# Feed-forward token chunks of 512, 512 and 128 columns in place of three of 384

**Profiler page.** One profiled execution on the slowest core, in us unless ns is written; L12 is line 12 of the kernel. 1 busy time (PEld: TensorE's weight loads), 2 busy tenths in 40 slices (PEclk: granted clock), 3 DMA queues, 4 the chain that ended last, 5 costly groups with the idle time before them and its releaser, 6 DMA issues. The chain is left out here.

```text
span 2886.9 us, 38111 instructions
## 1 busy us (share of the span) xinstructions
PE 2714.9 (94%) x15412; PEld 2441.3 (85%) x15412; DVE 1381.5 (48%) x2539; ACT 673.3 (23%) x1228; POOL 155.3 (5%) x116
## 2 busy tenths in 40 slices
PE   6999999999998999976988989989799999999998
PEld 6999999999997799975777766667799999999997
DVE  5333333333335598986777723333333333333335
ACT  4101111111022323133666532221211111111112
POOL 0000000000001021831000000000000000000000
PEclk9999999999998999998999989999899999999999
DMA  4111111111003121213000335540211111111101
GB/s 150 54 44 44 44 44 44 44 33 39 22 17 107 48 94 63 79 48 119 30 23 30 110 104 178 178 161 1 88 44 44 44 44 44 44 44 44 44 7 66
DMA packets 117273, 180.97 MB, mean 63 GB/s; under 512 B 11424, under 2 KB 75048, under 8 KB 117168
## 3 DMA queue, kind: packets, MB, share of 16 engines
q1 hardware_dynamic: 113520, 165.35, 17.3%
q0 software_dynamic: 3648, 14.16, 1.4%
HBM read 155.73 MB, written 31.11 MB: 65 GB/s over the span
## 5 line engine op out<-in xcount | busy, mean ns | idle before, releaser
L347 DVE TENSOR_TENSOR f_silu<-f_silu,f_pgu 128x384 f32<-128x384 f32 x132 | 73.2, 554 | 802.2 <-ACT f_silu L287 802.2
L185 PE MATMUL f_pgu<-r_T_hi,f_gh 128*128 128x384 f32 x1056 | 359.7, 341 | 15.8 <-DVE f_gl L331 9.6
L186 PE MATMUL f_pgu<-r_T_lo,f_gh 128*128 128x384 f32 x1056 | 358.7, 340 | 0.0
L187 PE MATMUL f_pgu<-r_T_hi,f_gl 128*128 128x384 f32 x1056 | 358.7, 340 | 0.0
L185 PE MATMUL f_pgu<-r_T_hi,f_uh 128*128 128x384 f32 x1056 | 357.9, 339 | 0.0
L186 PE MATMUL f_pgu<-r_T_lo,f_uh 128*128 128x384 f32 x1056 | 357.6, 339 | 0.0
L187 PE MATMUL f_pgu<-r_T_hi,f_ul 128*128 128x384 f32 x1056 | 357.6, 339 | 0.0
L368 DVE SCALAR_TENSOR_TENSOR r_x<-f_pyx,r_x 128x512 f32<-128x512 f32 x396 | 267.1, 689 | 181.3 <-PE f_pyx L187 178.9
L185 PE MATMUL f_pyx<-f_dh,f_h_hi 128*128 128x512 f32 x792 | 309.4, 391 | 0.3 <-DVE r_x L368 0.3
L186 PE MATMUL f_pyx<-f_dl,f_h_hi 128*128 128x512 f32 x792 | 308.8, 390 | 0.0
L187 PE MATMUL f_pyx<-f_dh,f_h_lo 128*128 128x512 f32 x792 | 308.2, 389 | 0.0
(11 more groups left out here) (228 smaller groups left out, 4533.2 us busy)
## 6 DMA issues: line engine op xcount, KB each, us to landing
f_raw_d<-in_ffn_w_down SPq DMA_DIRECT2D x22, 1024.0 KB, 4.9
f_raw_g<-in_ffn_w_gate SPq DMA_DIRECT2D x20, 1024.0 KB, 5.4
f_raw_u<-in_ffn_w_up SPq DMA_DIRECT2D x20, 1024.0 KB, 7.9
proj<-w_stage POOLq DMA_DIRECT2D x12, 1152.0 KB, 5.6
i_raw<-in_w_in SPq DMA_DIRECT2D x12, 1024.0 KB, 5.1
t_rows<-proj SPq DMA_DIRECT2D x32, 256.0 KB, 3.0
t_kc<-in_cache_a_k SPq DMA_DIRECT2D x8, 1024.0 KB, 7.5
t_vc<-in_cache_a_v SPq DMA_DIRECT2D x8, 1024.0 KB, 5.3
```

The lines of the kernel that those rows point to most:

```text
L185: pe.matmul(out, a[0], b[0], start=first, stop=False)
L186: pe.matmul(out, a[0], b[1], start=False, stop=False)
L187: return pe.matmul(out, a[1], b[0], start=False, stop=last)
L347: dve.tensor_tensor(silu[:, k % 2, :], silu[:, k % 2, :], pu[k % 2][:, 0:CW], ALU.mult).then_inc(s_free, 1)
```

**Starting point.**

| what | value |
|---|---|
| time, median of 3 | 2889.68 us |
| span of the profiled execution | 2886.9 us |
| TensorE (PE) busy | 2714.9 us, 94% |
| weight loads (PEld) busy | 2441.3 us, 85% |
| VectorE (DVE) busy | 1381.5 us, 48% |
| ScalarE (ACT) busy | 673.3 us, 23% |
| 250 to 850 us (inner steps of the first feed-forward phase) | PE busy 600.00 of 600.00 us, granted clock 1.00, DVE 215.92, ACT 66.64 |
| 2050 to 2800 us (inner steps of the second) | PE busy 750.00 of 750.00 us, granted clock 1.00, DVE 277.32, ACT 98.09 |

**Computes.**

```python
D_MODEL = 1024
D_FF = 2816

def _swiglu(h, wg, wu, wd):
    return (jax.nn.silu(h @ wg) * (h @ wu)) @ wd

def _macaron_ffn(x, g, wg, wu, wd):
    return x + 0.5 * _swiglu(_rmsnorm(x, g), wg, wu, wd)
...
    yp = _macaron_ffn(yp, ffn1_norm[l], ffn1_w_gate[l], ffn1_w_up[l], ffn1_w_down[l])
...
    yp = _macaron_ffn(yp, ffn2_norm[l], ffn2_w_gate[l], ffn2_w_up[l], ffn2_w_down[l])
```

**Patch.** The chunks of a slice become the row tiles 0 to 3, 4 to 7 and 8, so 512, 512 and 128 token columns; the silu buffer grows from 384 to 512 columns. All that is counted by chunk (waits of the down product, of the input norm, of `x` loads) follows the new edges. In the first phase, 7 steps of the norm's transposes stand ahead of the first chunk in place of 6, and the rest are placed in the first two chunks anew.

```diff
+TILES_TO = [4, 8, NT]
+CW = 4 * P
+
+def chunk_cols(c):
+    return slice((TILES_TO[c - 1] if c else 0) * P, TILES_TO[c] * P)
+
+def chunk_width(c):
+    return chunk_cols(c).stop - chunk_cols(c).start
...
-                load_x(sp, s_x, 0, CH + 2)
+                load_x(sp, s_x, 0, CH + 3)
...
-                act.activation(silu[:, k % 2, :], pg[k % 2][:, 0:CW], ACT.Silu).then_inc(s_silu, 1)
+                act.activation(silu[:, k % 2, 0:chunk_width(c)], pg[k % 2][:, 0:chunk_width(c)], ACT.Silu).then_inc(s_silu, 1)
...
-                cs = slice(c * CW, (c + 1) * CW)
+                cs, w = chunk_cols(c), chunk_width(c)
                 dve.wait_ge(s_silu, n)
-                dve.tensor_tensor(silu[:, k % 2, :], silu[:, k % 2, :], pu[k % 2][:, 0:CW], ALU.mult).then_inc(s_free, 1)
-                dve.wait_ge(s_y, NY * i + 2 * CH * (c + 1))
+                dve.tensor_tensor(silu[:, k % 2, 0:w], silu[:, k % 2, 0:w], pu[k % 2][:, 0:w], ALU.mult).then_inc(s_free, 1)
+                dve.wait_ge(s_y, NY * i + 2 * TILES_TO[c])
                 dve.wait_ge(s_free, n + 2)
-                dve.tensor_copy(h_hi[:, f, cs], silu[:, k % 2, :]).then_inc(s_hh, 1)
+                dve.tensor_copy(h_hi[:, f, cs], silu[:, k % 2, 0:w]).then_inc(s_hh, 1)
...
-                        for t in range(2 * CH):
+                        for t in range(TILES_TO[0] + 3):
                             first.pe(pe, t, pyx)
                     if norm and f == 0:
-                        pe.wait_ge(first.s_lo, CH * (c + 1))
+                        pe.wait_ge(first.s_lo, TILES_TO[c])
                     k = NCH * f + c
-                    cs = slice(c * CW, (c + 1) * CW)
+                    cs, w0 = chunk_cols(c), chunk_width(c)
...
-                            last = three_pass(pe, out[k % 2][:, 0:CW], (w[0][f][:, kt, :], w[1][f][:, kt, :]),
+                            last = three_pass(pe, out[k % 2][:, 0:w0], (w[0][f][:, kt, :], w[1][f][:, kt, :]),
                                               (xT_hi[:, kt, cs], xT_lo[:, kt, cs]), kt == 0, kt == KT - 1)
 
-                            if norm and k < NCH - 1 and kt % 4 == 3 and (n, kt) != (1, KT - 1):
-                                first.pe(pe, 2 * CH + CH * c + 2 * n + kt // 4, pyx)
+                            if norm and k == 0 and kt % 4 == 3:
+                                first.pe(pe, TILES_TO[0] + 3 + 2 * n + kt // 4, pyx)
+                            if norm and k == 1 and n == 0 and kt == 3:
+                                first.pe(pe, TILES_TO[1] + 3, pyx)
...
-                if k % (2 * CH) == 0:
-                    pe.wait_ge(s_h, 2 * NCH * i + NCH + t // CH + 3)
+                if half == 0 and t in (0, TILES_TO[0], TILES_TO[1]):
+                    pe.wait_ge(s_h, 2 * NCH * i + NCH + (0, TILES_TO[0], TILES_TO[1]).index(t) + 3)
```

More of the change, by code:

```diff
@@ L34 @@
 NCH = NT // CH
-CW = CH * P
+TILES_TO = [4, 8, NT]
[4 more added lines that the diff above has]
+    return chunk_cols(c).stop - chunk_cols(c).start
 H, HD = 8, 64
@@ L252, in _ @@
             if load_x:
-                load_x(sp, s_x, CH + 2, NT)
+                load_x(sp, s_x, CH + 3, NT)
             sp.dma_start(raw_d[:], wd_v[:, 0:2, :]).then_inc(s_rd, 16)
@@ L344, in dve_hidden @@
                 n = 2 * NCH * i + k + 1
-                cs = slice(c * CW, (c + 1) * CW)
+                cs, w = chunk_cols(c), chunk_width(c)
                 dve.wait_ge(s_silu, n)
-                dve.tensor_tensor(silu[:, k % 2, :], silu[:, k % 2, :], pu[k % 2][:, 0:CW], ALU.mult).then_inc(s_free, 1)
-                dve.wait_ge(s_y, NY * i + 2 * CH * (c + 1))
+                dve.tensor_tensor(silu[:, k % 2, 0:w], silu[:, k % 2, 0:w], pu[k % 2][:, 0:w], ALU.mult).then_inc(s_free, 1)
+                dve.wait_ge(s_y, NY * i + 2 * TILES_TO[c])
                 dve.wait_ge(s_free, n + 2)
-                dve.tensor_copy(h_hi[:, f, cs], silu[:, k % 2, :]).then_inc(s_hh, 1)
+                dve.tensor_copy(h_hi[:, f, cs], silu[:, k % 2, 0:w]).then_inc(s_hh, 1)
                 dve.wait_ge(s_hh, n)
-                dve.tensor_tensor(h_lo[:, f, cs], silu[:, k % 2, :], h_hi[:, f, cs].bitcast(F32), ALU.subtract).then_inc(s_h, 1)
+                dve.tensor_tensor(h_lo[:, f, cs], silu[:, k % 2, 0:w], h_hi[:, f, cs].bitcast(F32), ALU.subtract).then_inc(s_h, 1)
         def dve_step(dve, i, more, begun=False):
```

**Estimate beforehand.** TensorE, busy without a gap in the inner feed-forward steps, was taken as the bound. Gate and up's 958 + 230 - 1120 = +68 us, plus some 2 us at the start, led to 2960 us, range 2893 to 2982.

**Outcome.** Change in run time: +4.0%.

The changed kernel takes 3003.55 us (median of 4 runs, 3002.86 to 3005.59) against 2888.9 us for the kernel before on the same chip: 1.0395 times as long, 95% interval 1.038 to 1.0409, or 114.7 us more. The profiled execution took 3001.5 us from its first to its last instruction.

The account below looks back on a forecast made before the run.

Parts of the forecast that it names:

- narrow matmuls are limited by their weight load: Gate and up's 128-column matmuls: loading 128 columns of fp32 weights sets some 109 ns each, 230 us for 2112.
- The strongest way to the other side: Narrow gate and up matmuls: split operands' shorter load may hide, about 60 to 65 ns, time near 2863 us; faster 0.17.
- The term of the wide matmuls: Gate and up's 512-column matmuls: 4224 at 227 ns each, 958 us, against 1120 us for all 6336 before.
- The start: Ahead of the first chunk: four row tiles in place of three must be normed, adding some 2 us.
- +68 us in the slices: Gate and up matmuls: 958 us wide plus 230 us narrow, less 1120 us before, gives +68 us.
- VectorE and ScalarE are off the path: Inner feed-forward steps: both engines wait for TensorE, so their fewer, wider operations are off the path; no size given.

**Why the prediction was right in direction and too low.**

**Main cause.** The change turned 2112 of the 6336 gate and up matmuls into ones of 128 moving columns, and these stand 110.6 ns apart, as they can't follow each other faster than 128 stationary fp32 columns are loaded. At the 0.456 ns a column of the 512-column matmuls they would stand some 58 ns apart (an estimate from 233.3 ns); the 52 ns more, 2112 times, are 110 us. As all columns are some 10 us cheaper in such wide matmuls than in those of 384 (0.456 against 0.460 ns each), about 100 us are left, the bulk of the 114.7 us. With only half of the stationary columns loaded in these matmuls, and all 128 still moved, they stood 60.2 ns apart and the kernel took 2892.6 us in place of 3003.55 us. With chunks of 512, 384 and 256 columns, where a slice takes as long as with three of 384 (25.44 against 25.43 us), it took 2898.8 us. The kernel before took 2888.9 us. Halving the moving columns of the narrow chunk, with all 128 stationary ones loaded, left the distance at 110 ns wherever the clock was full.

**The forecast that narrow matmuls are limited by their weight load held.** It was argued from attention's 64-column products, plain fp32 and not split, 110 ns apart with about as long a load in the records. That was no proof for split operands; the two runs with half of the columns are. The distance was set at 109 ns, 1 ns under that row without a reason, and 110.6 ns was measured, which is 3.5 us over 2112 matmuls. The Trainium skill, "TensorE: Matmul & The Clock Gate", section "LDWEIGHTS (loading the stationary operand)", gives a load time in ns of the stationary columns divided by 1.2. By that, as an estimate, 128 columns would take 107 ns and 64 columns 53 ns. The measured distance of 110.6 ns agrees, 4 ns above; the 60.2 ns with 64 columns don't contradict it, but aren't a test, as 128 moving columns alone would take some 58 ns. The Trainium skill, "TensorE: Matmul & The Clock Gate", section "Back-to-back issue gap", states some 81 ns for a stream of load and matmul pairs of 128 columns. This case doesn't agree, and the measured 110.6 ns decides. The Trainium skill, "TensorE: Matmul & The Clock Gate", section "Weight-path perf modes — Fast Weight Load (FWL) and DoubleRow" says that the fast load isn't used for fp32 weights. The trace before agrees in kind, as a load of 128 columns lasts 98 ns in the records for bf16 and 189 ns for the split fp32 ones of gate and up.

**The strongest way to the other side did not occur.** The prediction allowed that a split operand's load may be shorter than that of plain fp32 and hide, with matmuls 60 to 65 ns apart and a time near 2863 us. Split operands load no faster: 110.6 ns beside the 110 ns of attention's plain fp32 products.

**The term of the wide matmuls was mis-sized; this is the step that put the time out of the range.** It took the 512-column matmuls of gate and up at the 227 ns of the down product, 958 us for 4224 of them. They stand 233.3 ns apart, 986 us: 28 us more. The other misses, some 17 us together, would have left the time at 2976 us, inside the stated 2893 to 2982 us. The trace before had a sign of it: gate and up's own 177 ns at 384 columns, scaled by columns, gives 236 ns at 512 (an estimate), and the 227 ns came from another product. Moving the tiles at the end of on-chip memory by 32 bytes, to a multiple of 64, brought the distance to 229.0 ns and the time to 2980.8 us, so 4.3 of the 6.6 ns depend on where tiles lie. The prediction took the two products as alike without a row on that; the other 2.3 ns stay open.

**The start was taken as 2 us and cost 8.3 us.** The prediction counted only the fourth row tile ahead of the first chunk, and at less than its 4.7 us. The second chunk now needs eight normed tiles, and TensorE waits 4.06 us for them, where the waits between chunks were 1.48 us before. The last 1 us may be the clock, whose mean was 0.97 in place of 1.00 from the first gate matmul to the first down product.

**The sum.** Predicted were +68 us in the slices and +2 us at the start. Measured were 44 x 2.32 = +102 us and +8.3 us, and the last 4 us lie between the feed-forward phases: from the first transpose at the end of the first phase to attention's first value product it was 480.9 us before and 485.4 us after. That stretch was 483.7 us with chunks of 512, 384 and 256, 482.5 us with half of the stationary columns and 481.1 us with the shift. The mean granted clock of the stretch was 0.94 before and 0.93 after, but it was 0.95 with half of the stationary columns, where the stretch was still 1.6 us longer than before; so the clock alone doesn't explain the 4 us, and their cause stays open.

**That VectorE and ScalarE are off the path held.** In the inner steps TensorE was busy without a gap before and after (600.00 of 600.00 us from 250 to 850 us), so what the other two engines do there isn't waited for.

**What to carry to other kernels.**

Add up matmuls by the distance between their starts, taken for each width, and not by columns: with new fp32 weights for each matmul, moving 128 columns cost 110.6 ns and 256 cost 120 ns. So a remainder is better shared (512, 384 and 256, or three of 384) than left as a narrow tail. The wider chunks don't pay for such a tail, as wide matmuls cost nearly the same per column (0.456 ns at 512, 0.460 ns at 384). Take a distance from the same product, or at least one with operands in the same place, before it is multiplied by thousands.

**What the runs showed of the hardware beyond that.**

- Where tiles lie in on-chip memory can change the distance of matmuls. With the tiles at the end of on-chip memory 32 bytes lower, at a multiple of 64 bytes, 512-column matmuls came 229.0 ns apart in place of 233.3 ns, and the kernel took 2980.8 us in place of 3003.55 us. The kernel before has the same place for them; it wasn't tried shifted. Which of the tiles matters wasn't taken apart.
- Less work per matmul came with a lower clock, in the one run that tried it. With 64 moving columns in place of 128 in the narrow chunk, the matmuls stayed 110 ns apart at full clock. But 35 of the 44 narrow chunks ran at 1.2 GHz for part of the time: with mean granted clocks of 0.87 to 0.68 they took 5.91 to 7.51 us, where those at full clock took 5.27 to 5.29 us. With 128 moving columns all 44 took 5.30 to 5.32 us. The kernel took 3134.0 us in place of 3003.55 us, although half of these chunks' columns was left out.
